# Moving the product of gate and value from VectorE to GpSimd in a fused encoder layer

### Which function is being tuned?

```python
def conv_ffn(h, w_up, conv_w, conv_b, w_down):
    L = h.shape[1]
    a = h @ w_up                                   # 1024 -> 2 x 2816
    ap = jnp.pad(a, ((0, 0), (CONV_W - 1, 0), (0, 0)))
    c = ap[:, 0:L] * conv_w[0]
    for k in range(1, CONV_W):
        c = c + ap[:, k:k + L] * conv_w[k]
    c = c + conv_b
    gate, up = jnp.split(c, 2, axis=-1)
    return (jax.nn.silu(gate) * up) @ w_down
```

### Which lines change?

The operation that writes `arena` goes from the VectorE program into the GpSimd program; the gating before it stays. GpSimd now runs the 22 products of a period in order, with the four input-norm steps ahead of products 5, 8, 11 and 14 and the store of the keys behind product 6. At product 11 one wait is added.

```diff
--- before.py
+++ after.py
@@ -960,19 +960,11 @@
                 dve.scalar_tensor_tensor(out=c[:, 0:T], in0=a[:, 0:T], scalar=cst(C_CW + ch), in1=c[:, 0:T],
                                          op0=ALU.mult, op1=ALU.add).then_inc(*S.up("dve_conv", ("cw0", i, jc, br)))
 
-            def product(i, jc):
+            def gate(i, jc):
                 d = jc % 2
                 dve.wait_ge(*S.at(("tanh", i, jc)))
                 dve.scalar_tensor_tensor(out=cv[d][:, 0:T], in0=cv[d][:, 0:T], scalar=1.0, in1=cv[4 + d][:, 0:T],
                                          op0=ALU.add, op1=ALU.mult).then_inc(*S.up("dve_glu", ("gated", i, jc)))
-                dve.wait_ge(*S.at(("gated", i, jc)))
-                dve.wait_ge(*S.at(("cw0", i, jc, 1)))
-                if jc == 0 and i + 1 < NT:
-                    dve.wait_ge(*S.at(("cn", i + 1, 4)))
-                if jc == 16 and i + 1 < NT:
-                    dve.wait_ge(*S.at(("pmin", i + 1, 3)))
-                dve.tensor_tensor(out=arena[:, jc * T:(jc + 1) * T], in0=cv[d][:, 0:T], in1=cv[6 + d][:, 0:T], op=ALU.mult).then_inc(
-                    *S.up("dve_glu", ("glu", i, jc)))
 
             def period(i):
                 for tok in ORDER[i]:
@@ -980,11 +972,11 @@
                         jc, br = tok[1], tok[2]
                         convolve(i, jc, br)
                         if br == 0 and jc > 0:
-                            product(i, jc - 1)
+                            gate(i, jc - 1)
                         if i + 1 < NT and br == 1 and jc in (3, 5, 7, 9):
                             windows(i + 1, (jc - 3) // 2)
                     elif tok[0] == "down" and tok[2] == 0 and tok[3] == 3 and tok[1] == 0:
-                        product(i, NFC - 1)
+                        gate(i, NFC - 1)
                         dve.wait_ge(*S.at(("aff", "l1", i, 3)))
                     elif tok[0] == "down" and tok[2] == NFC - 1:
                         half, s = tok[1], tok[3]
@@ -1110,6 +1102,19 @@
                 pool.dma_start(out=out_d[i * T + s * 128:i * T + (s + 1) * 128, :], in_=htm[s][:, :]).then_inc(
                     *S.dma(f"out_stored{s}", ("stored", i, s)))
 
+            def product(i, jc):
+                d = jc % 2
+                pool.wait_ge(*S.at(("gated", i, jc)))
+                pool.wait_ge(*S.at(("cw0", i, jc, 1)))
+                if jc == 0 and i + 1 < NT:
+                    pool.wait_ge(*S.at(("cn", i + 1, 4)))
+                if jc == 11 and i + 1 < NT:
+                    pool.wait_ge(*S.at(("qs", i + 1, 7)))
+                if jc == 16 and i + 1 < NT:
+                    pool.wait_ge(*S.at(("pmin", i + 1, 3)))
+                pool.tensor_tensor(out=arena[:, jc * T:(jc + 1) * T], in0=cv[d][:, 0:T], in1=cv[6 + d][:, 0:T], op=ALU.mult).then_inc(
+                    *S.up("pool_glu", ("glu", i, jc)))
+
             def mixer_norm(j):
                 for s in range(size(j)[1]):
                     inverse_deviation(j, "l1", s)
@@ -1155,11 +1160,12 @@
             mixer_norm(0)
             for i in range(NT):
                 mixer_shift(i)
-                if 1 <= i + 1 < NT:
-                    store_keys(i + 1)
-                if i + 2 < NT:
-                    for s in range(4):
-                        input_norm(i + 2, s)
+                for jc in range(NFC):
+                    if i + 2 < NT and jc in (5, 8, 11, 14):
+                        input_norm(i + 2, (jc - 5) // 3)
+                    product(i, jc)
+                    if jc == 6 and i + 1 < NT:
+                        store_keys(i + 1)
                 for s in range(4):
                     output_norm(i, s)
                     if s > 0 and i + 1 < NT:
```

### What does the profiler show before the change?

How to read it: one execution, slowest core, us unless ns; L and a number is a source line. 1 busy time by engine, 2 the same in 40 slices (tenths; PEclk the granted TensorE clock), 3 DMA queues, 4 the chain that set the end, 5 groups by cost and what they waited for, 6 DMA issues and landing times.

```text
span 3227.1 us, 43202 instructions; the slowest of 8 cores (3187.0 to 3227.1 us)
## 1 busy us (share of the span) xinstructions
PE 2455.6 (76%) x11008; PEld 1037.8 (32%) x11008; DVE 1934.9 (60%) x2452; ACT 1637.4 (51%) x3681; POOL 622.3 (19%) x536
## 2 busy tenths in 40 slices
PE   0055477788868886888789977897889878899784
PEld 0021133333323332333333433343333333333331
DVE  1126258946794579647882678537873476614771
ACT  0024127632755266633785267743787258863350
POOL 3202211205120322022210412022210320003103
PEclk9985689899988998999899999999999999977776
DMA  9998954335333633444445534454444543334331
GB/s 163 147 210 172 142 140 128 104 121 173 127 108 97 192 120 113 110 148 140 132 117 132 178 123 124 115 153 141 128 138 107 165 133 99 102 104 134 110 102 49
DMA packets 131833, 422.77 MB, mean 131 GB/s; under 512 B 16000, under 2 KB 23424, under 8 KB 130736
## 3 DMA queue, kind: packets, MB, share of 16 engines
q1 hardware_dynamic: 103904, 303.87, 32.1%
q0 software_dynamic: 20320, 94.94, 13.8%
q10 hardware_dynamic: 7376, 21.19, 2.1%
HBM read 401.43 MB, written 77.92 MB: 149 GB/s over the span
## 4 chain that ended last, share of the span: by engine, by line
PE 31%; DVE 26%; issue 15%; DMA 11%; ACT 8%; POOL 7%; DVEq 1%; another core or an unknown queue 0%; ACTq 0%; SPq 0%; POOLq 0%
PE ps L504 9%; PE ps L303 6%; PE ps L413 5%; PE ps L431 5%; DVE sb_cv L957 5%; PE ps L488 4%; DVE sb_rec L894 4%; DMA sb_wslot<-wtb 3%; DVE sb_cv L966 3%; DVE sb_htm L938 3%; POOL sb_htm L1085 2%; ACT sb_cv L701 2%; POOL sb_htm L1082 2%; ACT sb_pt L657 2%; DVE sb_htm L789 2%
## 5 line engine op out<-in xcount | busy, mean ns | idle before, releaser
L488 PE MATMUL ps<-sb_hTh,sb_wslot 128*128 128x512 bf16 x2816 | 871.5, 403 | 35.8 <-ACT sb_cv L701 26.0
L657 ACT ACTIVATE sb_pt<-ps 128x512 bf16<-128x512 f32 (+5 forms) x1224 | 669.2, 562 | 274.4 <-PE ps L413 258.2
L303 PE MATMUL ps<-sb_hTx,sb_wslot 128*128 128x512 bf16 (+2 forms) x1872 | 442.7, 388 | 183.5 <-DMA sb_wslot<-wtb 90.3
L504 PE MATMUL ps<-sb_wslot,sb_arena 128*128 128x512 bf16 x1408 | 488.2, 401 | 33.6 <-DVE sb_htm L993 23.6
L413 PE MATMUL ps<-sb_qa,sb_kslot 96*128 96x512 bf16 x896 | 359.6, 401 | 136.2 <-ACT sb_pt L657 129.1
L894 DVE RECIPROCAL sb_rec<-ps 64x512 f32<-64x512 f32 (+1 forms) x72 | 217.1, 3015 | 389.0 <-PE ps L431 386.6
L488 PEld LDWEIGHTS ps<-sb_hTh,sb_wslot 128*128 128x128 bf16 x2816 | 278.6, 102 | 381.9 <-issue 162.3
L1073 POOL TENSOR_SCALAR sb_stat<-sb_stat 128x1 f32<-128x1 f32 (+1 forms) x98 | 32.8, 335 | 1853.5 <-DVE sb_stat L784 1819.4
L957 DVE SCALAR_TENSOR_TENSOR sb_cv<-sb_cv,sb_consts 128x512 f32<-128x512 f32 x352 | 269.1, 765 | 147.6 <-ACT sb_cv L701 142.6
L431 PE MATMUL ps<-sb_pt,sb_kslot 128*128 128x512 bf16 x896 | 354.6, 396 | 0.0
L960 DVE SCALAR_TENSOR_TENSOR sb_cv<-sb_cv,sb_consts 128x512 f32<-128x512 f32 x352 | 310.0, 881 | 37.4 <-DVE sb_cv L957 0.9
(11 more groups left out here) (104 smaller groups left out, 2915.5 us busy)
## 6 DMA issues: line engine op xcount, KB each, us to landing
sb_wslot<-wtb SPq DMA_DIRECT2D x454, 512.0 KB, 4.1
wtb<-wts POOLq DMA_DIRECT2D x54, 512.0 KB, 28.3
sb_kslot<-kvv SPq DMA_DIRECT2D x96, 256.0 KB, 4.8
sb_kslot<-kvk SPq DMA_DIRECT2D x96, 192.0 KB, 3.6
sb_xr<-x ACTq DMA_DIRECT2D x32, 512.0 KB, 5.4
res<-sb_xr POOLq DMA_DIRECT2D x32, 512.0 KB, 3.4
sb_htm<-res POOLq DMA_DIRECT2D x32, 512.0 KB, 6.9
out<-sb_htm POOLq DMA_DIRECT2D x32, 512.0 KB, 4.3
```

The source lines that it names most:

```text
L303: ins = pe.matmul(ps[b][0:lhsT(i).shape[1], 0:Tt], lhsT=lhsT(i), rhs=rhs(i), start=i == 0, stop=i == n - 1)
L488: ins = pe.matmul(ps[b][:, :], lhsT=wu[:, kc * 256 + br * 128:kc * 256 + (br + 1) * 128], rhs=hTh[:, kc * T:(kc + 1) * T], start=kc == 0, ...
L504: ins = pe.matmul(ps[b][:, :], lhsT=arena[:, kc * T + s * 128:kc * T + (s + 1) * 128], rhs=wd[:, (kc % 4) * 512:(kc % 4 + 1) * 512], start ...
L657: act.activation(out=p[0:M, n0:Tt], in_=ps[2 + k % 2][0:M, n0:Tt], func=AF.Exp, scale=ATTN_SCALE).then_inc(*S.up("act_exped", sig))
```

### What were the times without the change?

| | |
|---|---|
| time, median of 3 runs | 3208.86 us (3194.38 to 3317.75) |
| profiled execution | 3228.69 us; span of its slowest core 3227.1 us |
| spans of the cores | 3187.0 to 3227.1 us |
| TensorE matmul busy | 2455.6 us (76%) |
| VectorE busy | 1934.9 us (60%) |
| ScalarE busy | 1637.4 us (51%) |
| GpSimd busy | 622.3 us (19%) |
| chain that ended last | TensorE 31%, VectorE 26%, issue 15%, DMA 11%, ScalarE 8%, GpSimd 7% |

### What did the forecast say?

The prediction took the ring of ScalarE, VectorE and product in the up-projection as the bound: 49 us on binding waits, 19 on newly binding ones, 14 of queue, 15 back, net +67 on 3208.9; 3275 us, range 3225 to 3340.

### What happened to the run time?

Run time went up by 1.9%.

The changed kernel takes 3263.35 us (median of 4 runs, 3259.53 to 3268.67); the kernel before took 3203.75 us beside it (median of all 4 runs, 3194.38 to 3317.75). Ratios, and the times from here on, leave out the slow executions, such as the one of 3317.75 us (where the clocks are on record, one die ran clearly lower in them). The ratio is 1.0193, with a 95% interval of 1.0171 to 1.0215: about 60 us slower, and whether that is more or less than 2% stays open.

The account below looks back on a forecast made before the run.

Parts of the forecast that it names:

- ScalarE's wait for the product: Up-projection: ScalarE converts chunk jc only after product jc-2; it stood idle 188.3 us there, 82 of 176 times.
- the product would be 0.5 to 0.6 us later: Up-projection chunks: product ends 1.35 instead of 0.86 us after its gate; 49 us on the 82 waits that bind.
- a third of the 94 chunks: Up-projection chunks where ScalarE had not waited for the product: perhaps a third bind now, adding 19 us.
- VectorE is not freed: Up-projection, VectorE: 1.2 us of lockout under GpSimd's product replace the 0.86 us of product and wait removed per chunk.
- the queue behind the input norm: GpSimd, four products in each of six stages wait behind the input norm: 58 us at most, 14 us on the path.
- slack and a higher clock: Slack in attention and a higher granted clock on a less dense TensorE: perhaps 15 us back.
- The strongest way to the other side: Outside the last stages idle time and attention hide both costs; only the last pays 22 x 0.6 us: 3220 us; no separate chance.

### Why was the prediction right in direction and size, and where its steps missed?

The main cause is shown: the product lies in a ring (ScalarE may convert chunk jc only when product jc-2 is done), and on GpSimd it is done later. In the last up-projection stage it is 2.62 us from the start of the gating to ScalarE's next start, where it was 1.70 us, and a chunk takes 5.60 instead of 4.68 us: the same 0.92 us. With the product on GpSimd and nine tenths of the lockout of VectorE kept (while GpSimd's product runs, a VectorE operation that reads two SBUF inputs took 1.57 us instead of 0.75), but ScalarE's first half released at the gating, the kernel took 3181.2 us instead of 3263.35. With a late release alone, through three one-column GpSimd operations in place of any product, it took 3250.8 us, where without product or delay it took 3117.3 us; that release was 0.16 us later than the changed kernel's. The rival, the lockout of VectorE by GpSimd, is real: in a kernel that leaves the product out, an unawaited GpSimd operation of its size cost 69 us over the 3117.3 us. But that is less than the 91 us that the product on VectorE costs over the same floor, and such a kernel is faster than the one before (ratio 0.9925). That ScalarE has to wait for the operation is worth the 77 us between its 3186.2 us and the changed kernel's 3263.35.

The prediction was 3275 us (3225 to 3340), slower by over 2% a little likelier than within 2%. Measured were 3263.35 us and a ratio of 1.0193 (1.0171 to 1.0215), which doesn't decide between those two. Point by point:

- That ScalarE's wait for the product is what acts, and that the product ends later on GpSimd: right. Its wait rose from 188.3 to 235.4 us.
- That the product would be 0.5 to 0.6 us later: mis-sized. It was 0.92 us in the last stage, and 0.78 us on average over all chunks. The GpSimd time was estimated at 1.2 us as half of a 1024-column operation; it is 1.25 us at the least, 1.375 us on average, and 1.58 us in the last stage, since the lockout works both ways: the 64 products that began under a VectorE operation with two SBUF inputs took 1.57 us on average, the other 112 at most 1.28 us. That delay of the product itself is 0.33 of the 0.92 us, and without it the forecast would have fitted. Handing over took 0.20 us, not 0.15. The last stage grew by 18.0 us, not 13.
- That a third of the 94 chunks in which ScalarE didn't wait for the product would bind now: wrong. ScalarE waited 87 times instead of 82; the waits that were there grew, by 47.1 us in all. Attention hid much of it, as the stages show: the seven stages with attention grew by 36.9 us together, 0.25 us for each of their 147 counted chunks, and the one with attention and no input norm by 0.6 us, where the last, which has neither, grew by 18.0.
- That VectorE is not freed, as 1.2 us of lockout replace 0.86 us: the sign was wrong. VectorE lost 98.8 us over 176 products, 0.56 us each, less than the 0.69 us of its own product, and its busy time fell by 23.1 us. Only 120 two-input operations of VectorE began while a product ran, and in the last stage GpSimd's 1.58 us stretched the one beneath it by 0.82 us, as 0.46 us passed beside a VectorE operation already begun. The relief shows nowhere in the time, as VectorE waited 94.5 us more for ScalarE.
- That the queue behind the input norm costs 14 us on top: probably too much. With these 24 products given back to VectorE, the stages concerned took 11.8 us less, and 6.6 us of that is their equal share of the growth, so an estimate of 5 us is left for the queue. The 1.75 us that was counted ahead of each store was also an exception: in the kernel before, GpSimd's waits ahead of its 33 such stores come to 19.7 us, 0.60 us each. The whole time (ratio 1.0166, 1.0104 to 1.0228) can't confirm any of this, so the size stays open.
- That slack and a higher clock give 15 us back: no run shows such a term, and the clock went the other way. On cores 4 to 7 the mean granted clock was 0.914 to 0.919 before and 0.909 to 0.910 after. What the lower clock costs isn't separated from the rest; the last stage had the same clock before and after on core 5 (0.96 and 0.97) and grew by 18.0 us all the same.
- The strongest way to the other side, that only the last stage pays and the time is 3220 us: didn't happen. The last stage has 18.0 of the 54.9 us of the up-projection stages; the six with input norm have 36.3.

So the net was nearly right partly by luck, because misses cancelled: each product was later than forecast, and fewer chunks paid for it.

The Trainium skill, page "GPSIMD Engine Reference", section "3.1 Elementwise — side-by-side cycle accounting", puts a two-input GpSimd operation at about 2.6 cycles of 1.2 GHz per element, an estimate of 1.11 us for 512 columns. The shortest product of the trace took 1.25 us, and the measurement decides.

### What carries over to other kernels?

Before moving an operation to an idle engine, ask what waits for its result: where it frees a double buffer in a ring of in-order engines, its latency counts (here 0.92 us a chunk in the tightest stage), not the busy time that it takes off the full engine. Look for a way to take the operation out of the ring first: letting the step before it write its result elsewhere, so that one of the two buffers was free an operation earlier, was worth 82 us with the product on GpSimd and about 25 us with it on VectorE. And an idle GpSimd isn't free time beside VectorE: the 512-column product that it reads from SBUF stretched VectorE's two-input operations, which took back 98.8 of the 121.9 us that VectorE had been spared.

### What did the runs show of the hardware that was not expected?

- The lockout costs VectorE less than GpSimd's time. A product-sized operation of 1.58 us added 0.64 us to the chunk of a VectorE that works back to back (3.82 to 4.46 us), since a VectorE operation already under way runs on and the blocked one ended only 0.55 us after GpSimd (0.55 to 0.65 us in the 120 cases of the changed kernel), less than its own 0.75 us.
- The delay is mutual: the product took 1.25 to 1.28 us, but 1.57 us on average (64 of 176, up to 1.67) where it began under a VectorE operation with two SBUF inputs, so that the lockout also lengthens the release. The 19 products that began under a VectorE reciprocal, which reads PSUM, were not delayed: 1.25 to 1.28 us.
- Three one-column operations on GpSimd, which compute next to nothing, took 1.68 us from the first start to the last end in the last stage and 1.54 us on average, longer than a product of 512 columns (1.375 us on average), and left VectorE's busy time alone (1817.2 against 1812.1 us).
